# Expert chain buffers filled during routing, and the opening joined to the in-projection with four column strips

**Profiler page.** How to read it: one execution, slowest core, us unless ns; L and a number is a source line. 1 busy time by engine, 2 the same in 40 slices (tenths; PEclk the granted TensorE clock), 3 DMA queues, 4 the chain that set the end, 5 groups by cost and what they waited for, 6 DMA issues and landing times. The chain is left out here.

```text
span 2267.1 us, 54302 instructions
## 1 busy us (share of the span) xinstructions
PE 1954.6 (86%) x23177; PEld 1514.6 (67%) x23177; DVE 996.8 (44%) x2260; ACT 671.3 (30%) x1593; POOL 545.3 (24%) x661
## 2 busy tenths in 40 slices
PE   6899999988746996698998998968989749999986
PEld 1788888868743784598987988957878623333322
DVE  1567455324785341654654554544255331111116
ACT  2401111136655543333442432322032101111113
POOL 0000000003740000543553551212200023344423
PEclk9899999998976988799998998988999859999998
DMA  6133333313303425212111110004532257766546
GB/s 261 60 111 109 119 119 119 119 43 132 113 31 111 166 88 170 71 41 52 43 43 47 36 32 15 4 19 159 176 114 75 84 213 293 258 237 231 205 147 269
DMA packets 118216, 268.40 MB, mean 118 GB/s; under 512 B 28688, under 2 KB 75376, under 8 KB 110832
## 3 DMA queue, kind: packets, MB, share of 16 engines
q1 hardware_dynamic: 75440, 150.41, 19.2%
q0 software_dynamic: 25920, 98.09, 11.9%
q10 hardware_dynamic: 16640, 16.78, 2.5%
HBM read 318.82 MB, written 62.77 MB: 168 GB/s over the span
## 5 line engine op out<-in xcount | busy, mean ns | idle before, releaser
L323 PE MATMUL b_ps<-b_h_hi,b_w_lo 128*128 128x512 f32 (+1 forms) x672 | 240.0, 357 | 8.3 <-DVE b_h_lo L397 8.3
L323 PE MATMUL b_ps<-b_h_lo,b_w_hi 128*128 128x512 f32 (+1 forms) x672 | 239.1, 356 | 0.0
L323 PE MATMUL b_ps<-b_h_hi,b_w_hi 128*128 128x512 f32 (+1 forms) x672 | 238.8, 355 | 0.0
L2017 DVE TENSOR_TENSOR q_zz<-d_two_i,q_pn 128x128 f32<-128x128 f32 x400 | 100.4, 284 | 109.0 <-PE q_pn L1870 108.3
L323 PEld LDWEIGHTS b_ps<-b_h_hi,b_w_lo 128*128 128x128 f32 x672 | 128.3, 191 | 26.1 <-issue 8.5
L323 PEld LDWEIGHTS b_ps<-b_h_hi,b_w_hi 128*128 128x128 f32 x672 | 128.1, 191 | 17.7
L323 PEld LDWEIGHTS b_ps<-b_h_lo,b_w_hi 128*128 128x128 f32 x672 | 128.4, 191 | 17.2
L2148 POOL TENSOR_TENSOR q_ny<-q_sm,d_istack 128x256 f32<-128x256 f32 x80 | 57.9, 724 | 294.9 <-DVE q_sm L2007 294.9
L501 POOL DMA_DIRECT2D sig_scratch<-b_stage x20 | 11.5, 574 | 467.3 <-ACT b_stage L461 467.3
L2091 ACT ACTIVATE q_yy<-q_pn 128x128 f32<-128x128 f32 x320 | 79.6, 275 | 140.9 <-PE q_pn L1880 140.2
L1870 PE MATMUL q_pn<-q_ny,q_yy 64*64 64x64 f32 x2560 | 107.3, 222 | 16.1 <-ACT q_yy L2091 12.7
(11 more groups left out here) (502 smaller groups left out, 4952.2 us busy)
## 6 DMA issues: line engine op xcount, KB each, us to landing
b_wmod<-in_w_mod ACTq DMA_DIRECT2D x16, 1024.0 KB, 6.6
w_first<-in_w_in SPq DMA_DIRECT2D x14, 1024.0 KB, 4.7
ys_scratch<-f_out SPq DMA_DIRECT2D x28, 512.0 KB, 4.6
sig_scratch<-b_stage POOLq DMA_DIRECT2D x20, 640.0 KB, 3.5
c_bc<-row_scratch SPq DMA_DIRECT2D x20, 512.0 KB, 3.9
su_scratch<-d_stage SPq DMA_DIRECT2D x16, 640.0 KB, 3.3
a_wmod<-in_w_mod SPq DMA_DIRECT2D x4, 2048.0 KB, 15.2
e_x<-sig_scratch SPq DMA_DIRECT2D x32, 256.0 KB, 2.9
```

Of the source, the lines that this page charges most:

```text
L323: mm = pe.matmul(ps[j % 2][:, n, 0:width], rounded(wt[:, j // 2, k, (j % 2) * P:(j % 2 + 1) * P]), rounded(ht[:, k, first:first + width]), ...
L2017: dve.tensor_tensor(zz[:, h], c.two_i[:, :].unsqueeze(1).to_broadcast([P, 2, RC]), p_n[h], ALU.subtract).then_inc(z_set[h], 1)
```

**Old kernel.**

| what | value |
|---|---|
| time, median of 3 runs | 2269.6 us (2265.55 to 2273.13) |
| the profiled execution's own time | 2268.73 us |
| its span | 2267.1 us |
| TensorE matmul, busy | 1954.6 us (86%) |
| VectorE, busy | 996.8 us (44%) |
| ScalarE, busy | 671.3 us (30%) |
| GpSimd, busy | 545.3 us (24%) |
| first matmul of the in-projection starts | 76.53 us into the span |
| first matmul of the experts starts | 1854.65 us into the span |

**Task.**

```python
def trunk_layer(x, mod, ...):
    shift1, scale1, gate1, shift2, scale2, gate2 = jnp.split(mod[:, None, :], 6, axis=-1)   # mod = silu(c) @ w_mod + b_mod
    h = rmsnorm(x, p['norm1_g']) * (1 + scale1) + shift1
    xa, ub, o_pre, ga, gb = jnp.split(h @ p['w_in'], IN_SPLITS, axis=-1)                    # 1024 -> 3584
    ...                                                                                    # two scans, merge, w_out
    h = rmsnorm(x, p['norm2_g']) * (1 + scale2) + shift2
    x = x + gate2 * hier_moe(h, p)       # 16 experts, two per token: (silu(t @ w1) * (t @ w3)) @ w2, inner width 256
    return x, ...
```

**Modification.** The two opening phases become one, without the barrier between them. The tiles are scaled by their norm on two engines and transposed without gain and shift, ahead of most of the modulation. Each modulation part is multiplied in four column strips of TensorE, each over two of the eight blocks of the inner dimension, and a small matmul with a selecting matrix adds the strips. The parts are taken in the order 0, 2, 1, 3, so that half of the feature blocks has its gain and shift after two parts. Gain, shift and the split of `h` are done by feature block, and the first two projection blocks run by halves of the feature blocks: block 0 first half, the last two modulation parts, block 1 first half, then the second halves. In the expert part, the four chain buffers are loaded during routing with the experts 0, 4, 9 and 14, and the first indirect load of a chain is left out where its expert is the one already there; else it waits for the earlier load and goes as before. Buffers of the early stage share space with later ones (not shown).

```diff
-def phase_a(c):
...
+PART_ORDER = (0, 2, 1, 3)
+HALF = KD // 2
+TURNS = len(BLOCKS) * KD
+TURN_RING = 6
+
+
+def phase_ab(c):
...
+            for i in range(3):
+                if i == 2:
+                    sp.dma_start(w[:, :, :], io["w_in"][0]).then_inc(w_first_in, 16)
+                sp.dma_start(part_space[i], io["w_mod"][PART_ORDER[i]]).then_inc(part_in[i], 16)
+            for b in range(2):
+                sp.dma_start(last_space[b], io["w_mod"][PART_ORDER[3]][:, b * HALF:(b + 1) * HALF]).then_inc(part_in[3], 16)
             sp.wait_ge(w_split, 1)
             load(sp, 0, 1)
...
+            def turn(n):
+                b, k = divmod(n, KD)
+                first, width = BLOCKS[b]
+                if k == 0:
+                    tiles = (first + width) // P
+                    pe.wait_ge(dve_scaled, (tiles + 1) // 2)
+                    pe.wait_ge(act_scaled, tiles // 2)
+                if n >= TURN_RING:
+                    pe.wait_ge(act_evac if n % 2 == 0 else dve_evac, (n - TURN_RING) // 2 + 1)
+                for i in range(width // P):
+                    mm = pe.transpose(turn_space(n)[:, i * P:(i + 1) * P], x[:, first // P + i, k * P:(k + 1) * P], c.ident[:, :])
+                mm.then_inc(turned, 1)
+
+            def modulation_rows(i):
+
+                pe.wait_ge(part_in[i], 16 if i < 3 else 32)
+                if i >= 1:
+                    pe.wait_ge(row_set, i)
+                for k in range(2):
+                    for lane in range(4):
+                        mm = pe.matmul(prow[32 * lane:32 * lane + 2, :], c.cs[:, 2 * lane + k, :], part_rows(i, 2 * lane + k), start=(k == 0), stop=(k == 1))
+                mm.then_inc(w_used, 1)
+
+            def modulation_columns(i):
+
+                pe.wait_ge(row_set, i + 1)
+                for j in range(4):
+                    mm = pe.matmul(c.pm[:, 4 * PART_ORDER[i] + j, :], rows[:, i % 2, j * P:(j + 1) * P], pick[:, :], start=True, stop=True)
+                mm.then_inc(part_turned, 1)
+
+            def project_half(j, half, h_waits):
+                for k in range(half * HALF, half * HALF + HALF):
+                    if h_waits:
+                        pe.wait_ge(h_split, k + 1)
+                    for n, (first, width) in enumerate(BLOCKS):
+                        for i, (wt, ht) in enumerate(((w_lo, h_hi), (w_hi, h_lo), (w_hi, h_hi))):
+                            mm = pe.matmul(ps[j][:, n, 0:width], rounded(wt[:, 0, k, j * P:(j + 1) * P]),
+                                           rounded(ht[:, k, first:first + width]), start=(k == 0 and i == 0), stop=(k == KD - 1 and i == 2))
+                if half == 1:
+                    mm.then_inc(projected, 1)
+
+            def project(j):
                 for n, (first, width) in enumerate(BLOCKS):
-                    if h_waits:
-                        pe.wait_ge(h_split, n + 1)
                     for k in range(KD):
                         for i, (wt, ht) in enumerate(((w_lo, h_hi), (w_hi, h_lo), (w_hi, h_hi))):
                             mm = pe.matmul(ps[j % 2][:, n, 0:width], rounded(wt[:, j // 2, k, (j % 2) * P:(j % 2 + 1) * P]),
                                            rounded(ht[:, k, first:first + width]), start=(k == 0 and i == 0), stop=(k == KD - 1 and i == 2))
                 mm.then_inc(projected, 1)
+
...
+            pe.wait_ge(ident_set, 2)
+            pe.wait_ge(cond_silu, 1)
+            pe.wait_ge(rows_clear, 1)
+            for n in range(KD):
+                turn(n)
+            modulation_rows(0)
+            for n in range(KD, 2 * KD):
+                turn(n)
+            pe.wait_ge(pick_set, 1)
+            modulation_columns(0)
+            for n in range(2 * KD, TURNS):
+                turn(n)
+            modulation_rows(1)
+            modulation_columns(1)
+            pe.wait_ge(w_split, 1)
+            evacuated(pe, TURNS)
+            project_half(0, 0, True)
+            modulation_rows(2)
+            modulation_columns(2)
+            modulation_rows(3)
+            modulation_columns(3)
+            project_half(1, 0, False)
+            project_half(0, 1, True)
+            project_half(1, 1, False)
+            for f in range(2, 8):
                 if f % 2 == 0:
                     pe.wait_ge(w_split, f // 2 + 1)
-                if f >= 2:
-                    pe.wait_ge(copied, f - 1)
-                project(f % 4, h_waits=(f == 0))
+                pe.wait_ge(copied, f - 1)
+                project(f % 4)
...
+            def evac(n):
+                b, k = divmod(n, KD)
+                first, width = BLOCKS[b]
+                dve.wait_ge(turned, n + 1)
+                dve.tensor_copy(c.y[:, k, first:first + width], turn_space(n)[:, 0:width]).then_inc(dve_evac, 1)
+
+            def rows_out(i):
+                dve.wait_ge(w_used, i + 1)
+                if i >= 2:
+                    dve.wait_ge(part_turned, i - 1)
+                dve.tensor_copy(rows[:, i % 2], prow[:, :]).then_inc(row_set, 1)
+
+            def modulation(half):
+                dve.wait_ge(part_turned, 2 * half + 2)
+                cols = slice(half * HALF, half * HALF + HALF)
+                dve.tensor_tensor(c.mod[:, 0:16, :].rearrange("p (a k) s -> p a k s", a=2)[:, :, cols], c.pm[:, 0:16, :].rearrange("p (a k) s -> p a k s", a=2)[:, :, cols],
+                                  c.vec[:, 0:16].rearrange("p (a k) -> p a k", a=2)[:, :, cols].unsqueeze(3).to_broadcast([P, 2, HALF, 2]), ALU.add).then_inc(mod_half, 1)
+                dve.wait_ge(mod_half, 2 * half + 1)
+                norm1 = VEC["norm1_g"] + half * HALF
+                dve.scalar_tensor_tensor(c.gain[:, 0, cols], c.mod[:, 8 + half * HALF:8 + half * HALF + HALF, :], 1.0,
+                                         c.vec[:, norm1:norm1 + HALF].unsqueeze(2).to_broadcast([P, HALF, 2]), ALU.add, ALU.mult).then_inc(mod_half, 1)
+                dve.wait_ge(mod_half, 2 * half + 2)
+
+            def scale_h(k):
+                if k >= 2:
+                    dve.wait_ge(h_split, k - 1)
+                for cols, gain, shift in streams(k):
+                    dve.tensor_scalar(stage[:, k % 2, cols], c.y[:, k, cols], gain, shift, ALU.mult, ALU.add).then_inc(h_set, 1)
+
+            def low_h(k):
+                dve.wait_ge(h_set, 2 * k + 2)
+                dve.wait_ge(h_hi_set, 2 * k + 2)
+                dve.tensor_tensor(rounded(h_lo[:, k]), stage[:, k % 2], h_hi[:, k], ALU.subtract).then_inc(h_split, 1)
+
+            def split_half(half):
+                for k in range(half * HALF, half * HALF + HALF + 1):
+                    if k < half * HALF + HALF:
+                        scale_h(k)
+                    if k > half * HALF:
+                        low_h(k - 1)
+            dve.memset(prow[:, :], 0.0).then_inc(rows_clear, 1)
+            dve.wait_ge(ident_set, 2)
+            dve.tensor_reduce(pick[:, :], c.ident[:, :].rearrange("p (l m) -> p m l", m=32)[:, 0:2], AX.X, ALU.add).then_inc(pick_set, 1)
+            dve.wait_ge(squares, TILES)
+            dve.tensor_scalar(stat[:, 1], stat[:, 0], 1.0 / D, NORM_EPS, ALU.mult, ALU.add).then_inc(mean_set, 1)
+            dve.wait_ge(std_set, 1)
+            dve.reciprocal(stat[:, 1], stat[:, 2]).then_inc(rstd_set, 1)
+            dve.wait_ge(rstd_set, 1)
+            for t in range(0, TILES, 2):
+                dve.tensor_scalar(x[:, t], x[:, t], stat[:, 1, t:t + 1], None, ALU.mult).then_inc(dve_scaled, 1)
+            for n in range(1, KD, 2):
+                evac(n)
+            rows_out(0)
+            for n in range(KD + 1, TURNS, 2):
+                evac(n)
+            rows_out(1)
             split_w(0, 0)
-            for n, (first, width) in enumerate(BLOCKS):
-                dve.wait_ge(h_hi_set, n + 1)
-                cols = slice(first, first + width)
-                dve.tensor_tensor(rounded(h_lo[:, :, cols]), c.y[:, :, cols], h_hi[:, :, cols], ALU.subtract).then_inc(h_split, 1)
+            modulation(0)
+            evacuated(dve, TURNS)
+            dve.wait_ge(turned, TURNS)
+            split_half(0)
+            rows_out(2)
+            rows_out(3)
+            modulation(1)
+            split_half(1)
             split_w(0, 1)
...
+            for t in range(1, TILES, 2):
+                act.activation(x[:, t], x[:, t], ACT.Copy, scale=stat[:, 1, t:t + 1]).then_inc(act_scaled, 1)
+            for n in range(0, TURNS, 2):
+                b, k = divmod(n, KD)
+                first, width = BLOCKS[b]
+                act.wait_ge(turned, n + 1)
+                act.activation(c.y[:, k, first:first + width], turn_space(n)[:, 0:width], ACT.Copy).then_inc(act_evac, 1)
+            act.wait_ge(w_first_in, 16)
             high_w(0, 0)
-            for n, (first, width) in enumerate(BLOCKS):
-                cols = slice(first, first + width)
-                act.activation(rounded(h_hi[:, :, cols]), c.y[:, :, cols], ACT.Copy).then_inc(h_hi_set, 1)
+            evacuated(act, TURNS)
```

(172 more changed lines are left out.)

**Forecast.** Both places were taken as stretches where TensorE waits or works little, ahead of a long TensorE-bound stretch, so savings reach the end. 2269.6 - 26 (opening) - 14 (experts), 1 us kept back for the clock: 2231 us, range 2214 to 2249.

**Effect.** New time over old: 0.9829, so faster.

The kernel after takes 2230.32 us (median of four runs, 2225.62 to 2231.92) against 2267.57 us before (median of four runs: the three of the table before, and one more): a ratio of 0.9829, 95% interval 0.9803 to 0.9855, or 37 us less. Its profiled execution took 2231.92 us, with a span of 2230.3 us against 2267.1 us.

What follows compares the result with a forecast made beforehand.

Steps and rivals of the forecast that it cites:

- Four column strips: Opening: four strips running side by side bring each modulation part from 7.03 us of TensorE to about 1.8 us.
- Two parts and the transposes: Opening: the first two modulation parts and the transposes should be over near 40 us.
- a pause of some 7 us: Opening, first projection: TensorE pauses some 7 us while the last two modulation parts go through rows, copy and columns.
- TensorE then waits for the second half of h: Opening, after the pause: TensorE waits for the second half of h; no separate size given.
- The opening gives 26 us: Opening: first two projection blocks end near 80 us against about 106 us before, a gain of 26 us.
- The experts give 14 us: Expert part: removed weight waits and slow clock, less the added memsets, give 14 us.
- 8 of the first wait: Experts: 8 us come off TensorE's 10.16 us wait for the first expert weights.
- 5.7 of the second: Experts: all of TensorE's 5.70 us wait for the weights of the second pair goes.
- 2 of slow clock: Experts: 2 us of slow clock behind the second pair's wait for weights go too.
- less 1 for memsets: Ahead of routing: four more memsets cost 1 us, taken off the experts' gain.
- Where a guess misses, its load has the queues nearly to itself: Experts: expert 0 is certainly in its buffer; where another guess misses, its load runs on nearly free queues; no size.
- The strongest way to a slower kernel: Strips run serially, half clock through both first projection blocks, 12 MB advance loads delay first gather: about 2278 us; slower 0.04.

**Why the prediction was right, with one step and one size off.**

The forecast was 2231 us (2214 to 2249) and the kernel takes 2230.3. The cause stands in two places of the span: 23.5 us come from the opening, up to the copy of the second projection block out of PSUM (106.9 us into the span before, 83.4 after), and 14.8 us from the stretch between the start of routing and the last expert output (394.8 us before, 380.0 after). That the time itself is met within 1 us is in part luck: the forecast gain was 39 us and the measured one is 37, and the median of the kernel before, 2269.6 us in the forecast, is 2 us lower with its fourth run.

- *Four column strips bring a modulation part (a quarter of the product that gives gain and shift of the first norm) from 7.03 to about 1.8 us.* Right: 1.90 us. This is the main cause in the opening: with the whole change but the eight products of a part in one strip, parts take 7.03 us again and 19.9 of the opening's 23.5 us are lost. The strips put into the old order alone give 13.0 us, the new order alone 3.7 us; together they give more, likely because in the old order the shorter parts run into the wait for their loads (1.21 and 2.02 us there). Not all four parts took 7.03 us before, as the prediction has it: the first two took 16.34 us together. The Trainium skill ("TensorE: Matmul & The Clock Gate", section "Measured speedup vs the span model") has 2.38 times for three column tiles and 3.07 for four row tiles; the four column strips here give 7.03 / 1.90 = 3.7 times, more than either.
- *Two parts and the transposes are over near 40 us, a pause of some 7 us follows for the last two parts.* Right: the second part ends at 39.1 us, and the pause lasts from 54.9 to 62.2 us, 7.3 us.
- *TensorE then waits for the second half of h.* This step failed: from 62.2 to 83.0 us TensorE is busy for all of the 20.80 us. VectorE has the first feature block (128 of the 1024 features) of the second half ready at 66.4 us, while TensorE works through the first half of block 1 until 69.2 us.
- *The opening gives 26 us.* This is the size that was off: 23.5 us, and 20 to 24 us over all traces. The count put the second block's end near 80 us, and it comes at 83. The parts and the pause were sized right, so the 3 us lie ahead of the pause, on VectorE. The prediction lets VectorE feed the projection next, from near 40 us. But the columns of the second part end only at 41.0 us, VectorE splits the first weight block from 39.80 to 42.08 us, a step that the prediction leaves out, and the first scaling starts at 42.41 us. A feature block then takes VectorE 2.6 us (1.14 for the scaling and 1.48 for the subtraction), not 2.4. The slow clock adds little: the granted clock is 0.52 from 46.1 to 49.3 us, where matmuls over 512 columns start 0.43 us apart and later ones 0.23, but TensorE has caught up by the third feature block, whose first matmul starts at 51.19 us, right behind the subtraction that ends at 51.13. Behind the pause the clock is 1.00. The kernel before starts its projection in the same way, with a granted clock of 0.50 from 76.5 to 82.0 us.
- *The experts give 14 us: 8 of the first wait, 5.7 of the second, 2 of slow clock, less 1 for memsets.* These terms add up to 14.7, which the prediction writes as 14; measured are 14.8 us (13 to 15 over all traces), and nearly term by term. From routing's start the first layer begins 6.6 us earlier (47.8 us after it before, 41.2 now): TensorE's wait of 10.2 us shrinks to 0.8, while the gather of the token rows costs 2.1 us more and the four memsets delay routing by 0.6 us. The second pair gains 5.3 us more, and 2.9 us lie between it and the first output, where the granted clock no longer starts at 0.50. With the guesses counted as wrong the weights are loaded twice, the waits return (7.9 and 5.0 us) and 12.7 us of this stretch are lost again. So the right guesses are the cause, not the early traffic.
- *Where a guess misses, its load has the queues nearly to itself.* Right for the one that missed, in the second pair: its first-layer weights, loaded as before, landed 8.5 us after their issue, at 1833.8 us, and the layer started at 1837.0 without waiting for them. No run has a single miss in the first pair.
- *The strongest way to a slower kernel*, 2278 us by a sum whose terms the prediction doesn't list, was strips that run one after the other, half clock through both first blocks and a delayed gather. With one strip to a part the kernel was still 16.7 us faster than before; the slow clock lasted for some 3 us of the projection and the gather's delay was 2.1 us.

That both parts reach the end was argued from TensorE being busy without a gap behind the opening. The runs bear it out: with the opening alone the kernel took 2242.4 us and with the experts alone 2253.0, where the kernel before took 2262.4 on the same chip. Those 20.0 and 9.4 us add up to less than the 37 to 39 us of both together. The stretches of the traces add up (23.5 and 14.7), and the 1700 us between them, with the same instructions, differ by 7 us from trace to trace. Whether this spread also made the sum of the halves smaller is not shown.

**What to carry to other kernels.**

Where a matmul has very few output rows (two here), split its inner dimension over column strips and add the strips by the small matmul that is needed anyway: four strips took 1.90 us here where one took 7.03. Then use the time until its operands land for work that doesn't need its result. Where a buffer's content depends on data but is likely known, load the likely content while the DMA engines are nearly idle (11 GB/s here from 1812 to 1838 us, during routing before) and skip the real load when the guess holds; count what the early traffic delays (here a gather by 2 us) against the wait that it removes. Read such gains by the length of the stage that changed, since the rest of the same kernel moved by as much as half of the smaller gain here (7 us of 14.8).

**What the runs showed that was not expected.**

- The stretch from the second projection block to routing has the same work in all eight traces and took 1694.5 to 1701.4 us. In its longest part, the scan, the window of the kernel after shows a mean granted clock of 0.89, and that of the same kernel run again 0.91 and 4 us less. First the kernel after, then the second run (window and length; busy time of TensorE, its weight loads, VectorE, ScalarE and GpSimd; granted clock, DMA share, GB/s):

```profile
845.00:1515.60 670.60, 553.99 (x16060) 531.59 (x16059) 340.50 (x1059) 238.88 (x796) 252.49 (x336) 0.89 0.17 47
```

```profile
844.60:1511.00 666.40, 549.43 (x16059) 526.54 (x16057) 341.47 (x1059) 238.87 (x796) 252.14 (x336) 0.91 0.17 48
```

- The new opening itself is not the same in every trace: the first modulation part took 1.90 us in two of them and 3.16 and 3.58 us in two others, with a granted clock shown as 1.00 in all four, and the copy of the second block stands 2 us later in the latter. The traces don't show why.
- A gather of 0.5 MB, issued while 12.6 MB of advance loads were on their way at about 400 GB/s, delayed TensorE by 2.1 us only. The Trainium skill ("DMA: Bandwidth & Descriptors", section "Queues, rings and completion order") has each DMA engine take turns between its queues by packets. The trace agrees from 1819.0 us on: from there to 1820.6 us both queues move packets. But the gather was issued at 1816.18 us, and for 2.8 us the loads' queue alone moved any; in the kernel before, with idle queues, the gather's first packets came 1.7 us after its issue. At its issue the loads had 1.46 MB left, so the delay is that of a gather near the end of the loads; one issued in their midst was not measured.
